# Even projection cut at 384, 384 and 416 columns, forget-gate weight parts side by side, one weight unit and several splits moved

**Trace summary.** The page is one execution under the profiler, slowest core; times in us unless marked ns, Lnnn a source line. Parts: engine busy times, 40 slices in busy tenths (PEclk is TensorE's granted clock), DMA queues, the critical chain, the costliest instruction groups (busy, mean ns, idle before and its releaser), DMA issues.

```text
span 2052.2 us, 26293 instructions
## 1 busy us (share of the span) xinstructions
PE 2034.9 (99%) x10354; PEld 1710.4 (83%) x10354; DVE 1541.2 (75%) x2455; ACT 1081.9 (53%) x1339; POOL 31.2 (2%) x42
## 2 busy tenths in 40 slices
PE   9999999999999999999999999999999999999998
PEld 7888788888888888888888888888888888888887
DVE  7886668876987567888675755899989857767775
ACT  6445654446444556444557556656566654444443
POOL 0100000000000000000100000000000000000000
PEclk9999999999999999999999999999999999999999
DMA  7654345554555342555554435476699998777773
GB/s 266 220 191 178 124 149 200 190 191 179 199 191 193 145 173 95 200 190 200 190 194 155 172 136 201 145 234 228 226 293 289 294 338 318 297 310 284 275 289 113
DMA packets 96601, 433.75 MB, mean 211 GB/s; under 512 B 7680, under 2 KB 41104, under 8 KB 51936
## 3 DMA queue, kind: packets, MB, share of 16 engines
q1 hardware_dynamic: 95152, 426.50, 58.3%
q0 software_dynamic: 1328, 5.58, 0.8%
HBM read 397.45 MB, written 34.60 MB: 211 GB/s over the span
## 4 chain that ended last, share of the span: by engine, by line
PE 96%; DVE 2%; ACT 1%; issue 1%; DMA 0%; SPq 0%; POOL 0%; POOLq 0%; DVEq 0%; ACTq 0%
PE banks L310 24%; PE banks L312 24%; PE banks L311 24%; PE banks L2377 12%; PE banks L2376 5%; PE banks L315 3%; PE banks L2298 1%; PE banks L971 1%; PE banks L939 1%; PE banks L2379 1%; DVE w_lo L277 1%; PE banks L2134 0%; ACT w_hi L272 0%; DMA h<-in_x 0%; ACT arena L1002 0%
## 5 line engine op out<-in xcount | busy, mean ns | idle before, releaser
L277 DVE TENSOR_TENSOR w_lo<-raw,w_hi 128x2048 fp32r<-128x2048 f32 x336 | 768.8, 2290 | 280.2 <-ACT w_hi L272 279.6
L272 ACT ACTIVATE w_hi<-raw 128x2048 fp32r<-128x2048 f32 x336 | 642.5, 1914 | 490.3 <-PE banks L312 472.8
L310 PE MATMUL banks<-w_hi,x_both 128*128 128x512 f32 (+1 forms) x1584 | 619.5, 391 | 2.5 <-ACT w_hi L272 0.7
L312 PE MATMUL banks<-w_hi,x_both 128*128 128x512 f32 (+1 forms) x1584 | 615.2, 388 | 0.0
L311 PE MATMUL banks<-w_lo,x_both 128*128 128x512 f32 (+1 forms) x1584 | 614.8, 388 | 0.0
L310 PEld LDWEIGHTS banks<-w_hi,x_both 128*128 128x128 f32 x1584 | 297.5, 188 | 65.1 <-issue 1.6
L312 PEld LDWEIGHTS banks<-w_hi,x_both 128*128 128x128 f32 x1584 | 297.4, 188 | 61.7
L311 PEld LDWEIGHTS banks<-w_lo,x_both 128*128 128x128 f32 x1584 | 297.6, 188 | 59.4
L310 PE MATMUL banks<-w_hi,a_both 128*128 128x512 f32 x608 | 239.5, 394 | 0.2 <-DVE a_both L1059 0.2
L312 PE MATMUL banks<-w_hi,a_both 128*128 128x512 f32 x608 | 236.9, 390 | 0.0
L311 PE MATMUL banks<-w_lo,a_both 128*128 128x512 f32 x608 | 236.7, 389 | 0.0
(11 more groups left out here) (221 smaller groups left out, 1715.5 us busy)
## 6 DMA issues: line engine op xcount, KB each, us to landing
raw<-in_w SPq DMA_DIRECT2D x338, 1024.0 KB, 4.8
parked_t<-arena SPq DMA_DIRECT2D x32, 512.0 KB, 9.5
arena<-parked_t SPq DMA_DIRECT2D x8, 2048.0 KB, 9.9
arena<-parked_a SPq DMA_DIRECT2D x32, 512.0 KB, 5.8
parked_a<-one_i SPq DMA_DIRECT2D x21, 512.0 KB, 8.2
parked_a<-mid SPq DMA_DIRECT2D x11, 512.0 KB, 7.7
raw<-in_w SPq DMA_DIRECT2D x8, 256.0 KB, 6.0
one_i<-in_alibi POOLq DMA_DIRECT2D x1, 1024.0 KB, 5.2
```

The source lines that it names most:

```text
L272: act.activation(w_hi[:, u % RING, :, :], raw[:, u % RING, :, :], ACT.Copy).then_inc(*act_done.mark("w_hi", u))
L277: e.tensor_tensor(w_lo[:, u % RING, :, :], raw[:, u % RING, :, :], f32(w_hi[:, u % RING, :, :]), ALU.subtract).then_inc(*dve_done.mark("w_ ...
L310: pe.matmul(out, hi, w_hi[:, s, b, 0:width], start=start, stop=False)
L312: return pe.matmul(out, lo, w_hi[:, s, b, 0:width], start=False, stop=stop)
```

**Old kernel.**

- median of three runs: 2055.26 us
- profiled execution, its own time: 2054.01 us
- its span in the profile: 2052.2 us
- TensorE (PE) busy: 2034.9 us, 99%
- VectorE (DVE) busy: 1541.2 us, 75%
- ScalarE (ACT) busy: 1081.9 us, 53%
- chain that ended last: PE 96%, DVE 2%, ACT 1%, issue 1%

**Task.**

```python
def even_mixer(h, w_in, sinks, cq_norm, w_uq, ckv_norm, w_ukv, w_out):      # w_in: 1024 x 1184
    a_q, a_k, a_v, c_q, c_kv, k_rope = jnp.split(h @ w_in, idx, axis=-1)    # 512, 128, 128, 256, 128, 32 columns
    out_a = swa_sink_attention(a_q, a_k, a_v, sinks)
    q = rms_norm(c_q, cq_norm) @ w_uq
    kv = rms_norm(c_kv, ckv_norm) @ w_ukv
    ...
def odd_mixer(h, w_in, b_f, w_out):                                         # 3 * 1024 columns and 16 forget gates
    q, k, v, f_logit = jnp.split(h @ w_in, [w, 2 * w, 3 * w], axis=-1)
    logf = jax.nn.log_sigmoid(f_logit.astype(jnp.float32) + b_f.astype(jnp.float32))
    logc = jnp.cumsum(logf, axis=1)
    out = fox_attention(q.reshape(shp), k.reshape(shp), v.reshape(shp), logc)   # 16 heads of 64
    return out @ w_out
```

**Patch.** The 1184 columns of the even input projection are cut into slices of 384, 384 and 416 columns instead of 512, 512 and 160 (the last was computed as 256). The slices go in the order 2, 1, 0, where it was 1, 2, 0. ScalarE's and VectorE's programs follow that order; VectorE finishes the second half of the norm before one low part. The high and low parts of the forget gates' weights lie side by side, so that one matmul of 32 columns does two products; a matmul with a constant folds the two halves where a transpose stood. In the odd mixer one high part is made ahead of the exponential of the forget gates, and unit 6 stands ahead of the attention's steps: step s is followed by unit 7 + s, which was unit 6 + s. The copies and splits that ScalarE and VectorE make at step s stay where they were. The first two pieces of the tokens are loaded from ScalarE's queue. Twelve matmuls that nobody reads stand at the end of TensorE's program.

```diff
+EV_WIDTHS = (384, 384, 416)
+EV_COLS = (0, 384, 768, 1184)
...
-        f_hi, f_lo = sb("f_hi", [KC, HEADS_C], F32R), sb("f_lo", [KC, HEADS_C], F32R)
+        f_both = sb("f_both", [KC, 2, HEADS_C], F32R)
+        f_hi, f_lo = f_both[:, :, 0, :], f_both[:, :, 1, :]
...
         def tensor_even(pe, prev, hand):
-            for at, n in enumerate((1, 2, 0)):
-                pair, width = PIN_BANKS[n], (BLK, BLK, 256)[n]
+            for at, n in enumerate((2, 1, 0)):
+                pair, width = PIN_BANKS[n], EV_WIDTHS[n]
...
         def scalar_even(act, prev, hand):
-            out_pin(act, 1, 0)
+            out_pin(act, 2, 0)
             split_hi(act, e0 + 2 + LEAD)
-            act.wait_ge(*dve_done["pin", 1])
-            act.wait_ge(*act_done["pin", 1])
-            scalar_squares(act, "cq", lambda t: pin[:, t, 768:1024], QLORA, 8)
-            split_hi(act, e0 + 3 + LEAD)
-            out_pin(act, 2, 0)
             act.wait_ge(*dve_done["pin", 2])
             act.wait_ge(*act_done["pin", 2])
+            scalar_squares(act, "cq", lambda t: pin[:, t, 768:1024], QLORA, 8)
             act.wait_ge(*act_done["square", "cq", 1])
             scalar_squares(act, "ckv", lambda t: pin[:, t, 1024:1152], KVLORA, 16)
+            split_hi(act, e0 + 3 + LEAD)
+            out_pin(act, 1, 0)
...
         def vector_even(dve, hand):
+            vector_normed(dve, "mix0", 1, "mix0")
             split_lo(dve, e0 + LEAD)
-            vector_normed(dve, "mix0", 1, "mix0")
             dve.wait_ge(*pool_done["cleared", "even"])
             split_lo(dve, e0 + 1 + LEAD)
-            out_pin(dve, 1, 1)
+            out_pin(dve, 2, 1)
             split_lo(dve, e0 + 2 + LEAD)
             vector_mean(dve, "cq", QLORA, 8)
+            vector_mean(dve, "ckv", KVLORA, 16)
             split_lo(dve, e0 + 3 + LEAD)
-            out_pin(dve, 2, 1)
-            vector_mean(dve, "ckv", KVLORA, 16)
+            out_pin(dve, 1, 1)
...
         def tensor_odd(pe, prev, hand):
             for k in range(KC):
-                for i, (w, x) in enumerate(((f_hi, x_hi), (f_lo, x_hi), (f_hi, x_lo))):
-                    last = pe.matmul(bank[0][0:HEADS_C, 0:T], w[:, k, :], x[:, k, :], start=k == 0 and i == 0,
-                                     stop=k == KC - 1 and i == 2)
+                last = pe.matmul(bank[0][0:2 * HEADS_C, 0:T], f_both[:, k, :, :].rearrange("p s h -> p (s h)"), x_hi[:, k, :],
+                                 start=k == 0, stop=k == KC - 1)
+                if k < KC - 1:
+                    pe.matmul(bank[0][0:HEADS_C, 0:T], f_hi[:, k, :], x_lo[:, k, :], start=False, stop=False)
+                if k == KC - 2:
+                    pe.matmul(bank[0][0:HEADS_C, 0:T], f_hi[:, KC - 1, :], x_lo[:, KC - 1, :], start=False, stop=False)
...
             unit(5)
             tensor_turn_c(pe)
+            unit(6)
...
             for s in range(N_CHAIN):
...
                 att_c[0].tensor_step(pe, s)
-                if s < 6:
-                    unit(6 + s)
+                if s < 5:
+                    unit(7 + s)
                 if 6 <= s < 10:
                     if s == 6:
                         pe.wait_ge(*act_done["c", 5])
                         pe.wait_ge(*dve_done["c", 5])
...
         def scalar_odd(act, prev, hand):
             out_c(act, 0, 0)
+            split_hi(act, o0 + 3 + LEAD)
             act.wait_ge(*dve_done["forget", "below"])
             act.activation(lf, nz, ACT.Exp).then_inc(*act_done.mark("forget", "exp"))
             act.wait_ge(*act_done["forget", "exp"])
             act.activation(lf, lf, ACT.Ln, bias=1.0).then_inc(*act_done.mark("forget", "ln"))
-            split_hi(act, o0 + 3 + LEAD)
             out_c(act, 0, 1)
...
         def tensor_program(pe):
             tensor_peer(pe, "cross")
+            tensor_idle(pe)
...
+        def load_x(e, c0, c1, loaded):
+            e.dma_start(h[:, :, c0:c1], a["x"][:, c0:c1].rearrange("(t p) d -> p t d", p=P)).then_inc(loaded, 16)
...
         def scalar_program(act):
+            load_x(act, 0, T, x_begun)
+            load_x(act, T, BLK, x_loaded[0])
...
         def sync_program(sp):
-            load_x(0, T, x_begun)
-            load_by_chunks(sp, 0, lambda: load_x(T, BLK, x_loaded[0]))
-            load_x(BLK, D, x_loaded[1])
+            load_by_chunks(sp, 0)
+            load_x(sp, BLK, D, x_loaded[1])
             load_by_chunks(sp, 1)
```

More of the change, by code:

```diff
@@ L81 @@
     [("ident", P), ("power", NT), ("trig_b", NT * 2 * (ROPE_B // 2)), ("trig_m", NT * 2 * (DM // 2)),
-     ("upto", NT * T), ("iota", NKEYS), ("causal", T), ("tri", P)])
+     ("upto", NT * T), ("iota", NKEYS), ("causal", T), ("tri", P), ("fold", HEADS_C)])
 def constants():
@@ L105, in constants @@
     put("tri", r[:, None] <= r[None, :])
+    put("fold", r[:, None] % HEADS_C == np.arange(HEADS_C)[None, :])
     slopes = 2.0 ** (-8.0 * np.arange(1, HEADS_A + 1) / HEADS_A)
@@ L240, in build @@
         e0 = first["ev_in"]
-        stored[e0:e0 + 6] = [e0 + 2, e0 + 3, e0 + 4, e0 + 5, e0, e0 + 1]
+        stored[e0:e0 + 6] = [e0 + 4, e0 + 5, e0 + 2, e0 + 3, e0, e0 + 1]
         g0, m0 = first["gmlp"], first["xkv"]
@@ L278, in split_lo, with load_by_chunks @@
                                 ALU.subtract).then_inc(*dve_done.mark("w_lo", u))
-        def load_by_chunks(sp, u, meanwhile=None):
+        def load_by_chunks(sp, u):
             size = P * UB * BLK
@@ L286, in load_by_chunks @@
                 sp.dma_start(raw[:, u, b, :], unit[:, b, :]).then_inc(chunk_loaded[u][b], 16)
-                if b == 0 and meanwhile:
-                    meanwhile()
         def split_hi_chunk(act, u, b):
@@ L1112, in latent @@
             return latents[:, k, :]
-        PIN_BANKS = ((4, 5), (4, 5), (6, 7))
+        PIN_BANKS = ((4, 5), (6, 7), (4, 5))
         def cq(t, k):
@@ L1135, in tensor_even @@
                     if n == 0 and i == 0:
+                        pe.wait_ge(*act_done["pin", 2])
+                        pe.wait_ge(*dve_done["pin", 2])
+                    if n == 0 and i == 1:
+                        tensor_lift(pe, "cq", cq, 0, 2, 0)
+                        tensor_lift(pe, "ckv", ckv, 0, 1, 1)
                         pe.wait_ge(*act_done["pin", 1])
                         pe.wait_ge(*dve_done["pin", 1])
[L1138 to L1142, removed]
                         tensor_turn(pe, "ka", lambda t, i: pin[:, t, 512:640], P, 0, 1, 2)
@@ L1145, in tensor_even @@
                     tensor_unit(pe, u, x_at(), KC, range(4 * i, 4 * i + 4), pair, width,
-                                ready=(lambda k: wait_lift(pe, "mix0", k)) if n == 1 else None,
-                                between=(lambda: tensor_normed(pe, "mix0", prev, 1)) if n == 1 and i == 0 else None,
+                                ready=(lambda k: wait_lift(pe, "mix0", k)) if n == 2 else None,
+                                between=(lambda: tensor_normed(pe, "mix0", prev, 1)) if n == 2 and i == 0 else None,
                                 name=("ev", n) if i else None)
@@ L1198, in out_pin @@
             signal = (act_done, dve_done)[t]
-            w = min(BLK, N_IN - n * BLK)
             psum = bank[PIN_BANKS[n][t]]
             e.wait_ge(*pe_done["block", "ev", n, t])
-            last = scale_out(e, t, psum[:, 0:w], pin[:, t, n * BLK:n * BLK + w])
+            last = scale_out(e, t, psum[:, 0:EV_WIDTHS[n]], pin[:, t, EV_COLS[n]:EV_COLS[n + 1]])
             if n == 1:
                 for side in range(2):
-                    last = scale_out(e, t, psum[:, 128:256].rearrange("p (h d) -> p h d", d=64),
+                    last = scale_out(e, t, psum[:, 256:384].rearrange("p (h d) -> p h d", d=64),
                                      v_a[:, t, :, side, side * 64:(side + 1) * 64])
@@ L1391, in tensor_odd @@
             for t in range(NT):
-                last = transpose_to(pe, bank[1][:, t * HEADS_C:(t + 1) * HEADS_C], zt[0:HEADS_C, t * P:(t + 1) * P])
+                last = pe.matmul(bank[1][:, t * HEADS_C:(t + 1) * HEADS_C], zt[0:2 * HEADS_C, t * P:(t + 1) * P],
+                                 const("fold")[0:2 * HEADS_C, :], start=True, stop=True)
             last.then_inc(*pe_done.mark("forget", 1))
@@ L1489, in vector_odd @@
             dve.wait_ge(*pe_done["forget", 0])
-            dve.tensor_copy(zt[0:HEADS_C, :], bank[0][0:HEADS_C, 0:T]).then_inc(*dve_done.mark("forget", "zt"))
+            dve.tensor_copy(zt[0:2 * HEADS_C, :], bank[0][0:2 * HEADS_C, 0:T]).then_inc(*dve_done.mark("forget", "zt"))
             dve.wait_ge(*pe_done["forget", 1])
@@ L2671, in sync_out, with tensor_idle @@
             sp.wait_ge(out_stored, 48)
+        def tensor_idle(pe):
+            for _ in range(4):
+                pe.matmul(bank[4][:, :], x_hi[:, 0, 0:P], w_hi[:, 0, 0, :], start=True, stop=True)
+            for _ in range(4):
+                pe.matmul(bank[5][:, :], x_hi[0:64, 0, 0:P], w_hi[0:64, 0, 0, :], start=True, stop=True)
+            for _ in range(4):
```

(13 more changed lines are left out.)

**Effect.** The edit cost 0.91% of the run time.

The changed kernel takes 2073.11 us (median of five runs, 2072.04 to 2076.09) against 2055.26 us before: 17.85 us more, a ratio of 1.0091 with a 95% interval of 1.008 to 1.0102. It is slower.

What follows compares the result with a forecast made beforehand. TensorE, busy 99% of the span and 96% of the last-ending chain, was taken as the bound. Waits of 17.5 us against 5.5 saved gave 12 net, plus 2 for the clock: 2069 us, between 2062 and 2075.

Steps and rivals of the forecast that it cites:

- The main cause: Odd mixer's attention steps: later units wait for slice copies that VectorE still makes at its steps' end; 17.5 us together.
- The waits: TensorE idle in the odd mixer's steps 1, 3 and 6: about 6.7, 6 and 5 us, together 17.5 us.
- the clock: TensorE's idling may lower the granted clock for a while, shown by no profile row; 2 us allowed.
- the 0.82 us wait: Ahead of the odd mixer's first scores: unit 6 fills this wait, saving 0.82 us.
- the widths: Even projection's 144 matmuls, at 384 and 416 columns, fall from 27.5 to 25.7 us: 1.8 us saved.
- the gates: Eight of the 24 gate matmuls, 256 columns wide, go: 0.9 us saved.
- order and earlier tokens: Earlier high part, reordered norm and earlier token loads: 2 us saved together, an estimate.
- Earlier tokens: Tokens loaded earlier at the start: part of a 2 us estimate shared with the earlier high part and reordered norm.
- The matmuls at the end: End of TensorE's program: they run beside the last copies and stores and cost nothing.

**Why the prediction was right, and what was sized wrong.**

The forecast was 2069 us, between 2062 and 2075, slower; measured were 2073.11 us.

**The main cause was the one foreseen.** In the odd mixer one weight unit (24 matmuls) was moved ahead of the attention's steps, so each later unit came one step earlier, while the copies that free its banks stayed at the end of VectorE's steps. TensorE stood idle for 6.70, 6.04 and 4.17 us behind these copies. With the unit alone put back among the steps the kernel took 2050.64 us where the change took 2073.11, and the stretch around the attention fell from 78.13 to 56.40 us (56.41 before).

**The waits were sized well.** The forecast had about 6.7, 6 and 5 us, and took 17.5 in all, where its terms give 17.7. The trace has 6.70, 6.04, and for the last 4.17 behind the copy and 0.53 ahead of it, 17.4 in all. It worked because nothing on the way from a step's scores to VectorE's copy is TensorE's: it could be read off the kernel before (7.17 us in the second step) and was 7.16 us afterwards.

**The term that was sized wrong was the clock.** The forecast allowed 2 us for it. After each of the three waits the granted clock was 0.50, the 1.2 GHz level, and matmuls of 512 columns followed each other after 0.43 instead of 0.23 us. The units behind the first two waits took 7.08 and 7.05 us; with these waits filled by matmuls that nobody reads, the clock stayed at 1.00 and the same units took 5.56 and 5.53 us. That is 1.5 us for each of two waits, and what stands between the third and the output projection took 13.00 us where it took 10.73 before, 2.3 us more: 5.3 us in all, 3.3 more than was allowed. The Trainium skill, "TensorE: Matmul & The Clock Gate", section "What's actually happening", says that the throttled clock is the default state and activity releases it, with two levels, 1.2 and 2.4 GHz. The trace agrees: 1.00 ahead of the idling, 0.50 behind it, 0.43 us for a matmul of 512 columns. By that rule waiting is dearer than the wait itself, which is what the filled waits show.

**The sum.** Waits 17.4 and clock 5.3, less the 0.82 us wait that the moved unit filled and a wait of 0.55 us that it merged with, are 21.4 us; the stretch measured 21.7. Outside it, the change was to save about 4.7 us: 1.8 by the widths, 0.9 by the gates, 2 by order and earlier tokens. With the unit put back the kernel took 2050.64 us against 2055.35 us for the kernel before, measured beside it: 4.7 us. That this meets the forecast so closely is in part luck. Between the two traces the saving is 3.9 us. The widths gave 1.8 of it: the even projection, from its first matmul to the query up-projection, took 27.76 us instead of 30.00, and 0.40 of that is a wait that is gone. The gates gave 1.0: their matmuls took 1.83 us (16 of them) instead of 2.81 (24). Order and earlier tokens gave the other 1.1, where the forecast had 2. In the profiled execution of the change the two earlier stretches saved only 2.7 us, since TensorE waited 1.3 us for a low part at 17.33 us, a wait that the run with the unit put back did not have. The first pieces of the weights took 7.6 us to land there and 6.6 us in that run; why is not shown.

**Earlier tokens.** The forecast took them as a part of the 2 us. With the unit put back, loading them from SyncE's queue again was 1.2 us slower, 2051.87 against 2050.64 us, of the forecast's sign but within overlapping intervals. The gain is small because the start pays for it. With the tokens on ScalarE's queue the constants, which start TensorE's first transposes, took 2.8 us to land and TensorE began at 3.61 us; with the tokens on SyncE's queue again they took 2.1 us and TensorE began at 2.92 us, but then waited 1.30 us for the tokens. The Trainium skill, "DMA: Bandwidth & Descriptors", section "Issuing engines are not separate DMA queues", says that transfers from different engines run on the same 16 DMA engines and interleave, so that another queue saves only issue time. The traces agree: the constants landed 0.7 us later with the tokens' transfers issued beside them.

**The matmuls at the end cost nothing**, as forecast: from the start of the last matmul that counts to the end of the span are 6.67 us before and 6.66 after.

**What the forecast did not see** is that the copies were only half of the matter. With them made a step earlier the kernel still took 2056.69 us, 6 us more than with the unit put back: step 5 had lost its unit but kept a split (the making of a later unit's high and low parts) that takes ScalarE 1.9 and VectorE 2.3 us, ahead of VectorE's next softmax step. TensorE waited 3.43 us for that and ran at half rate behind it. With this split moved to step 10 the wait moved to the step after it (3.10 us; 2055.66 us). So in both places that were tried a split without a unit of matmuls beside it made TensorE wait, and the move did not pay with the copies a step earlier. Whether another place for the split would have made it pay was not tested.

**What to carry to other kernels.**

Where engines run their programs in order, moving work on one engine moves every wait behind it: look up, for each piece that comes earlier, where the instruction that it waits for stands in the other engines' programs, and read from the trace how long that instruction comes after its own input. A wait of 0.8 us is not worth filling with work that stands beside another engine's 6 us. And count an idle TensorE as more than the wait: here 17.4 us of waits cost 5.3 us more through the clock.

**What was not expected of the hardware.**

Waiting lowered the clock even where the wait was only a part of a step. Behind the waits of 3.43, 4.17, 6.04 and 6.70 us of these runs the granted clock was 0.50 or 0.51 from the first matmuls on. Behind the wait of 3.10 us it was still 1.00 in the first microsecond and 0.54 in the second. Behind the waits of up to 1.3 us that TensorE has in the kernel before, once it has begun, the matmuls did not slow down, and between the odd mixer's steps its granted clock is 1.00 throughout. Matmuls that nobody reads, put into a wait, held the clock and saved time: 1.5 us for each of the two waits that were filled.
